# One instruction instead of two for converting, and for subtracting, each 16-block weight unit

## The chip, the cores and the metric

The kernel runs on one core of a Trainium2 chip. The metric is the device time of one execution in microseconds (us), the median of several runs. Besides the runs that are only timed there is one profiled execution; all rows below come from it.

## The reference

Two transformer blocks on 256 tokens of width 2048, all in float32. The first block:

```python
h = rmsnorm(x, pre_mix_g)
q_a, k_a, v_a, q_b, k_b, v_b, f_b = split(h @ w_in)
o_a = swa_sink_attention(q_a, k_a, v_a, sinks)        # 16 heads, window 128
o_b = forgetting_attention(q_b, k_b, v_b, log_sigmoid(f_b + b_forget))
x = x + rmsnorm(concat(rmsnorm(o_a), rmsnorm(o_b)) @ w_out)
u = causal_dwconv(rmsnorm(x) @ w_up, conv_w, conv_b)
x = x + rmsnorm((gelu(gate(u)) * val(u)) @ w_down)
```

The second block has a dilated and a block-sparse attention with 12 and 8 heads of 128, two gated branches, `w_out`, and an MLP `square(relu(h @ w_up)) @ w_down` of width 8192. The weights, some 460 MB, are read once.

## The kernel before, in words

**Split precision.** Every large product is made of float32 numbers that are split into a leading part and a residue, both of type float32r. A weight unit goes through three steps: SP issues loads into `raw`; ScalarE (ACT) converts `raw` to `whi`; VectorE (DVE) computes `wlo = raw - whi`. TensorE (PE) then multiplies `whi` by the leading part and the residue of the input (512 columns), and `wlo` by the leading part (256 columns).

**Units and tiles.** A unit is 16 blocks of 128 x 128 weights (14 in two of the `dn1` stages), that is 1 MB. It is loaded in two halves of 1024 columns. `raw` has 4 slots, each for one half; `whi` and `wlo` have 4 slots each, for whole units. In the stages with stationary weights (`pre`, `in1`, `out1`, `up1_*`, `dn1_*`, `out2`, `up2_*` and the last iteration of `dn2_3`) a block of weights is what PE loads, the input moves past it, and one output tile of 128 rows takes 16 blocks: one unit, 16 matmuls with `whi` and 16 with `wlo`. In `mix2` and the rest of `dn2_*` (`by_tokens`) the input is stationary and the weights move. `in2` has units of 12 blocks that are loaded and split in three pieces. There are 271 units with stationary weights among 459.

**The order around the split.** Every engine runs its own program in order, and semaphores tie them. `split` exists once for ACT (line 1337) and once for DVE (line 1662). `splits` (from `mtile`) calls it for the unit that lies AHEAD = 3 units before the one that PE begins on. In most tiles ACT first splits and then copies the half of the finished tile's bank to `tmp` (L1424); DVE first subtracts (L1681) and then reads the tile out (L1806, L1817 or L1843). What waits for what:

- SP loads into a slot of `raw` once `lo_done` says that DVE has subtracted the half that lay there (line 658): two units earlier.
- ACT converts once `landed` of the slot has come and `unit_used` says that PE is done with the unit that was in the slot of `whi`.
- DVE subtracts a half once `hi_done` has counted that half's conversion.
- PE waits for `lo_done` ahead of block 0 and ahead of block 8 of each unit, half by half.

```python
dve.wait_ge(hi_done, st.piece(it, k, half) + 1)
dve.tensor_tensor(wlo[:, slot, a * P:b * P], raw[:, h0 % RAW_SLOTS, 0:(b - a) * P],
                  whi[:, slot, a * P:b * P].bitcast(F32), ALU.subtract).then_inc(lo_done, 1)
```

**The stages that matter here.** `pre` has 3 units, and the norm of the input (`norm`, `fold`) is woven into it. `in1` has 8 iterations of 4 units: q of the window attention, q, k and v of the forgetting attention. Beside the 4 tiles each iteration carries the attention of the heads: scores (PE), maxima (DVE, L1898 and L1956/L1958), exponentials (ACT, L1438), reciprocals (DVE, L1971), scaling (ACT, L1445), transposes (PE, L1203), copies of the transposed probabilities to SBUF (DVE, L1975 and L1976), outputs (PE, `MB<-y,vN`), and og, aS and acc (DVE L1981, L1985, L1988; ACT L1516, L1517). The order of these steps among the tiles is written out in `STEPS["in1"]`. `up1_0` and `up2_0` begin with several tiles at once (`WIDE`), while the norm ahead of them is finished. A few units are split in halves at places of their own: the first of all, the fourth of `out1` (J0, K0, K1), and those of a stage that has a norm ahead of it (`NORM_BEFORE`).

Of the kernel before, what the change touches and what calls it, by code (L numbers as in the profile page):

```python
# [27 lines left out]
F32 = mybir.dt.float32  # L28
F32R = mybir.dt.float32r
ALU = mybir.AluOpType  # L30
ACT = mybir.ActivationFunctionType
AX = mybir.AxisListType

P = 128
# [28 lines left out]
RAW_SLOTS = 4  # L63
# [163 lines left out]
def build(nc, dram, out):  # L227
# [9 lines left out]
    with ctx:  # L237
        def sb(name, shape, dt=F32):
            return ctx.enter_context(nc.sbuf_tensor(name, shape, dt))

        def sem(name):
            return ctx.enter_context(nc.semaphore(name))


        raw = sb("raw", [P, RAW_SLOTS, UNIT * P // 2])
        whi = sb("whi", [P, W_SLOTS, UNIT * P], F32R)
        wlo = sb("wlo", [P, W_SLOTS, UNIT * P], F32R)
# [38 lines left out]
        def IN2_SLOT(j):  # L286
            return (2 * (ST["in2"].rbase % RAW_SLOTS) + j) % 8
# [12 lines left out]
        def by_tokens(st, it):  # L300

            return st.name == "mix2" or st.name in TOKENS and (st.name != TOKENS[-1] or it < 3)
# [5 lines left out]
        def depth(st, k):  # L308

            return MIX_UNITS[k][2] if st.name == "mix2" else 4  # L310

        def group_weights(tensor, slot, half, n):

            w = tensor[:, slot, 0:n * 4 * P].rearrange("p (k m n) -> p k m n", k=n, m=4)
            return w[:, :, 2 * half:2 * half + 2, :]

        def group_raw(slot, n):

            return raw[:, slot, 0:2 * n * P].rearrange("p (m k n) -> p k m n", m=2, k=n)

        def mix_block(f):

            row, col = divmod(f, 11)
            return 3 * row + col // 4, col % 4
# [58 lines left out]
        landed = [sem(f"landed{i}") for i in range(RAW_SLOTS)]  # L383
        landed8 = [sem(f"landed_in2_{i}") for i in range(8)]
        hi_done, lo_done = sem("hi_done"), sem("lo_done")
# [381 lines left out]
        def w0(v):  # L767

            return not isinstance(v, int) or v > 0
# [566 lines left out]
        def _(act):  # L1336
            def split(st, it, k, halves=(0, 1, 2)):

                slot = (st.ubase + k) % W_SLOTS
                u = st.u(it, k)  # L1340
                if w0(u - W_SLOTS + 1) and not (isinstance(it, int) and u < W_SLOTS):

                    act.wait_ge(unit_used, u - W_SLOTS + 1)
                if st.name == "in2":
                    dst = whi[:, slot, 0:3 * KPG * P].rearrange("p (k c n) -> p k c n", k=KPG, c=3)
                    for part in halves:
                        j = st.piece(it, k, part) - st.pbase

                        act.wait_ge(landed8[IN2_SLOT(j)], LANDED8[j])
                        act.activation(dst[:, :, part, :], raw8[:, IN2_SLOT(j), :].rearrange("p (k n) -> p k n", k=KPG),  # L1350
                                       ACT.Copy).then_inc(hi_done, 1)
                    return
                for half in [h for h in halves if h < 2]:
                    h0 = st.rbase + 2 * k + half
                    a, b = (0, st.half) if half == 0 else (st.half, st.blocks)

                    act.wait_ge(landed[h0 % RAW_SLOTS],
                                16 * (h0 // RAW_SLOTS + 1) + it * (16 * 2 * st.units // RAW_SLOTS))
                    if by_tokens(st, it):
                        act.activation(group_weights(whi, slot, half, depth(st, k)), group_raw(h0 % RAW_SLOTS, depth(st, k)),  # L1360
                                       ACT.Copy).then_inc(hi_done, 1)
                        continue
                    act.activation(whi[:, slot, a * P:b * P], raw[:, h0 % RAW_SLOTS, 0:(b - a) * P],  # L1363
                                   ACT.Copy).then_inc(hi_done, 1)

            def splits(st, it, p, last):
                for v in st.splits(p):
                    if v < st.units:
                        split(st, it, v)
                    elif not last:  # L1370
                        split(st, it + 1, v - st.units)
                    elif st.next:
                        split(st.next, 0, v - st.units)
# [287 lines left out]
        def _(dve):  # L1661
            def split(st, it, k, halves=(0, 1, 2)):

                slot = (st.ubase + k) % W_SLOTS
                if st.name == "in2":
                    h_w, l_w = (w[:, slot, 0:3 * KPG * P].rearrange("p (k c n) -> p k c n", k=KPG, c=3) for w in (whi, wlo))
                    for part in halves:
                        j = st.piece(it, k, part) - st.pbase
                        dve.wait_ge(hi_done, st.piece(it, k, part) + 1)
                        dve.tensor_tensor(l_w[:, :, part, :], raw8[:, IN2_SLOT(j), :].rearrange("p (k n) -> p k n", k=KPG),  # L1670
                                          h_w[:, :, part, :].bitcast(F32), ALU.subtract).then_inc(lo_done, 1)
                    return
                for half in [h for h in halves if h < 2]:
                    h0 = st.rbase + 2 * k + half
                    a, b = (0, st.half) if half == 0 else (st.half, st.blocks)
                    dve.wait_ge(hi_done, st.piece(it, k, half) + 1)
                    if by_tokens(st, it):
                        dve.tensor_tensor(group_weights(wlo, slot, half, depth(st, k)), group_raw(h0 % RAW_SLOTS, depth(st, k)),  # L1678
                                          group_weights(whi, slot, half, depth(st, k)).bitcast(F32), ALU.subtract).then_inc(lo_done, 1)
                        continue  # L1680
                    dve.tensor_tensor(wlo[:, slot, a * P:b * P], raw[:, h0 % RAW_SLOTS, 0:(b - a) * P],  # L1681
                                      whi[:, slot, a * P:b * P].bitcast(F32), ALU.subtract).then_inc(lo_done, 1)

            def splits(st, it, p, last):
                for v in st.splits(p):
                    if v < st.units:
                        split(st, it, v)
                    elif not last:
                        split(st, it + 1, v - st.units)
                    elif st.next:  # L1690
                        split(st.next, 0, v - st.units)
# [764 lines left out]
```

## Time and profile before

| | |
|---|---|
| median of 3 runs | 2538.33 us (2537.53 to 2539.14) |
| the profiled execution's own time | 2538.03 us |
| its span in the trace | 2536.2 us |
| granted TensorE clock | 1.00 over the whole span |
| DVE busy, ACT busy | 1709.6 us (67%), 1245.6 us (49%) |
| conversions of 1024 columns at L1363 | x478, 481.2 us |
| subtractions of 1024 columns at L1681 | x478, 583.8 us |
| DMA | 463.83 MB, mean 183 GB/s |

Times are microseconds from the start of the span. An engine's busy time is the time in which its instructions run; waiting for semaphores isn't in it. In the rows, `wlo<-raw,whi` is what is written and what is read, and `[0.77 <-ACT whi L1363]` is idle time of the engine just ahead of the instruction, with what ended it. PEld is TensorE's loading of weights, which overlaps PE. SPq is SP's queue.

### The profile page before, as it was taken

How to read it: one execution, taken by the hardware profiler on the slowest of the kernel's cores; microseconds unless marked ns; L12 is line 12 of the kernel's file. 1: busy time of each engine (PE TensorE's matmuls, PEld its weight loads, DVE VectorE, ACT ScalarE, POOL GpSimd, SP SyncE). 2: the span in 40 equal slices, each digit the busy share in tenths (PEclk: the TensorE clock that was granted, in tenths of full speed). 3: DMA queues.
4: the chain of work that ended last, by engine and by line, in shares of the span. 5: the costliest groups of instructions: out<-in, count | busy, mean ns of one | idle time of the engine just before them, and what ended most of it. 6: DMA issues, size and time to landing. Idle time of an engine off the chain costs nothing.

```text
span 2536.2 us, 40541 instructions
## 1 busy us (share of the span) xinstructions
PE 2516.3 (99%) x13898; PEld 2214.2 (87%) x13898; DVE 1709.6 (67%) x2710; ACT 1245.6 (49%) x2193; POOL 257.6 (10%) x298
## 2 busy tenths in 40 slices
PE   9999999999999999999999999999999999999999
PEld 7888888888888888889999988888888888888888
DVE  7778789966886788675555654447575574665664
ACT  6666555444444444556555554445454343443442
POOL 0000114311330233100000000001100000000000
PEclk9999999999999999999999999999999999999999
DMA  7454546656556556546555556655566555556564
GB/s 246 160 165 159 166 134 194 200 188 192 189 172 204 188 185 196 189 131 200 177 174 169 179 163 200 190 187 195 166 201 198 188 194 193 190 190 192 185 196 133
DMA packets 186983, 463.83 MB, mean 183 GB/s; under 512 B 17595, under 2 KB 45151, under 8 KB 186847
## 3 DMA queue, kind: packets, MB, share of 16 engines
q1 hardware_dynamic: 186174, 459.91, 56.7%
q0 software_dynamic: 672, 2.11, 0.3%
q8 instruction: 84, 1.38, 0.2%
q14 instruction: 53, 0.43, 0.1%
HBM read 459.81 MB, written 2.14 MB: 182 GB/s over the span
## 4 chain that ended last, share of the span: by engine, by line
PE 82%; DVE 9%; ACT 4%; issue 3%; DMA 1%; SPq 0%; POOL 0%; DVEq 0%; ACTq 0%; POOLq 0%
PE G L775 56%; PE SB L775 24%; DVE wlo L1681 3%; PE MB L775 2%; ACT y L1438 1%; DVE wlo L1670 1%; ACT whi L1363 1%; DVE y L1898 1%; DMA raw<-in_in 1%; DMA raw<-in_pre 0%; ACT y L1445 0%; PE SB L1284 0%; ACT whi L1350 0%; DVE og L1981 0%; ACT aS L1516 0%
## 5 line engine op out<-in xcount | busy, mean ns | idle before, releaser
L1681 DVE TENSOR_TENSOR wlo<-raw,whi 128x1024 fp32r<-128x1024 f32 (+1 forms) x542 | 652.2, 1243 | 82.8 <-ACT whi L1363 71.1
L1363 ACT ACTIVATE whi<-raw 128x1024 fp32r<-128x1024 f32 (+1 forms) x542 | 538.7, 1038 | 105.8 <-PE SB L775 42.8
L775 PE MATMUL SB<-whi,hS 128*128 128x512 f32 (+1 forms) x1856 | 549.2, 372 | 0.0
L775 PE MATMUL G<-hS,whi 128*128 128x512 f32 (+1 forms) x2240 | 544.1, 391 | 2.6 <-DVE wlo L1681 0.9
L775 PEld LDWEIGHTS G<-hS,whi 128*128 128x128 f32 x2240 | 407.7, 188 | 85.7 <-issue 3.4
L775 PE MATMUL G<-aS,whi 128*128 128x512 f32 (+1 forms) x1952 | 476.6, 390 | 1.0 <-DVE og L1806 0.7
L775 PEld LDWEIGHTS G<-aS,whi 128*128 128x128 f32 x1952 | 354.1, 188 | 67.6 <-DVE og L1806 1.2
L1424 ACT ACTIVATE tmp<-G 128x256 f32<-128x256 f32 x278 | 106.0, 382 | 618.1 <-PE G L775 618.1
L775 PEld LDWEIGHTS SB<-whi,hS 128*128 128x128 f32 x1856 | 344.4, 188 | 47.5
L1678 DVE TENSOR_TENSOR wlo<-raw,whi 128x1024 fp32r<-128x1024 f32 (+1 forms) x216 | 246.4, 1181 | 198.7 <-ACT whi L1360 198.2
L775 PE MATMUL SB<-wlo,hS 128*128 128x512 f32 (+1 forms) x928 | 343.5, 370 | 0.0
L1360 ACT ACTIVATE whi<-raw 128x1024 fp32r<-128x1024 f32 (+1 forms) x216 | 210.2, 1021 | 256.6 <-PE SB L775 208.1
L775 PEld LDWEIGHTS G<-hS,wlo 128*128 128x128 f32 x2208 | 287.8, 191 | 12.5
L775 PE MATMUL G<-hS,wlo 128*128 128x256 f32 x2208 | 294.4, 283 | 0.0
L775 PEld LDWEIGHTS G<-aS,wlo 128*128 128x128 f32 x1928 | 254.9, 191 | 13.7 <-DVE aS L1985 0.2
L775 PE MATMUL G<-aS,wlo 128*128 128x256 f32 x1928 | 261.0, 282 | 0.0
L775 PE MATMUL G<-whi,hS 128*128 128x384 f32 (+1 forms) x896 | 255.2, 356 | 1.3 <-DVE hS L2098 1.3
L1670 DVE TENSOR_TENSOR wlo<-raw,whi 128x512 fp32r<-128x512 f32 x240 | 151.4, 685 | 69.2 <-ACT whi L1350 68.8
L775 PEld LDWEIGHTS SB<-wlo,hS 128*128 128x128 f32 x928 | 174.3, 188 | 23.6
L775 PEld LDWEIGHTS G<-whi,hS 128*128 128x128 f32 x896 | 164.3, 188 | 13.4 <-DVE hS L2098 1.6
L775 PE MATMUL G<-wlo,hS 128*128 128x384 f32 (+1 forms) x448 | 156.9, 350 | 0.0
L1350 ACT ACTIVATE whi<-raw 128x512 fp32r<-128x512 f32 x240 | 134.2, 629 | 44.6 <-PE G L775 18.9
(208 smaller groups left out, 1938.0 us busy)
## 6 DMA issues: line engine op xcount, KB each, us to landing
raw<-in_up SPq DMA_DIRECT2D x304, 512.0 KB, 4.5
raw<-in_dn SPq DMA_DIRECT2D x160, 512.0 KB, 4.4
raw<-in_in SPq DMA_DIRECT2D x192, 256.0 KB, 3.2
raw<-in_in SPq DMA_DIRECT2D x64, 512.0 KB, 4.5
raw<-in_out SPq DMA_DIRECT2D x64, 512.0 KB, 4.5
raw<-in_mix SPq DMA_DIRECT2D x64, 512.0 KB, 4.2
raw<-in_dn SPq DMA_DIRECT2D x64, 448.0 KB, 3.8
raw<-in_mix SPq DMA_DIRECT2D x32, 384.0 KB, 3.8
```

What stands on the lines that cost most here:

```text
L775: return pe.matmul(o, w, m, start=start, stop=stop, skip_group_check=False)
L1350: act.activation(dst[:, :, part, :], raw8[:, IN2_SLOT(j), :].rearrange("p (k n) -> p k n", k=KPG), ACT.Copy).then_inc(hi_done, 1)
L1360: act.activation(group_weights(whi, slot, half, depth(st, k)), group_raw(h0 % RAW_SLOTS, depth(st, k)), ACT.Copy).then_inc(hi_done, 1)
L1363: act.activation(whi[:, slot, a * P:b * P], raw[:, h0 % RAW_SLOTS, 0:(b - a) * P], ACT.Copy).then_inc(hi_done, 1)
L1424: act.activation(tmp[:, st.bank(p), :], accumulator(st, it, p)[:, T:], ACT.Copy, scale=scale).then_inc(tmp_done, 1)
L1438: end = act.activation(probs[s][:, cols], probs[s][:, cols], ACT.Exp, bias=nm[:, m, n:n + 1], accum_out=den[:, s, n:n + 1])
L1670: dve.tensor_tensor(l_w[:, :, part, :], raw8[:, IN2_SLOT(j), :].rearrange("p (k n) -> p k n", k=KPG), h_w[:, :, part, :].bitcast(F32), ALU ...
L1678: dve.tensor_tensor(group_weights(wlo, slot, half, depth(st, k)), group_raw(h0 % RAW_SLOTS, depth(st, k)), group_weights(whi, slot, half, ...
L1681: dve.tensor_tensor(wlo[:, slot, a * P:b * P], raw[:, h0 % RAW_SLOTS, 0:(b - a) * P], whi[:, slot, a * P:b * P].bitcast(F32), ALU.subtract ...
L1898: end = dve.tensor_tensor_reduce(probs[s][:, o], bank[:, o], m, 1.0, LOWEST, ALU.add, ALU.max, mx[:, s, n:n + 1])
```

## The change

Where a unit's two halves are split together, and the stage isn't `by_tokens` or `in2`, ACT makes one ACTIVATE of 2048 columns (1792 in the 14-block stages) and DVE one TENSOR_TENSOR of as many. The loads, their semaphores and their sizes stay as they are. ACT waits for both halves' landings ahead of its instruction and raises `hi_done` by 2 at its end; DVE waits for the second count, and raises `lo_done` by 2 at its end. The places where a half stands alone keep two instructions. That makes 268 of the 271 units.

```diff
+        def both(st, it, k, halves):
+
+            a = (st.rbase + 2 * k) % RAW_SLOTS
+            return raw[:, a:a + 2, 0:st.half * P] if 0 in halves and 1 in halves and not by_tokens(st, it) else None
+
+        def two_pieces(tensor, st, slot):
+
+            return tensor[:, slot, 0:st.blocks * P].rearrange("p (h c) -> p h c", h=2)
...
+                source = both(st, it, k, halves)
+                if source is not None:
+                    for h0 in (st.rbase + 2 * k, st.rbase + 2 * k + 1):
+
+                        act.wait_ge(landed[h0 % RAW_SLOTS],
+                                    16 * (h0 // RAW_SLOTS + 1) + it * (16 * 2 * st.units // RAW_SLOTS))
+                    act.activation(two_pieces(whi, st, slot), source, ACT.Copy).then_inc(hi_done, 2)
                     return
...
+                source = both(st, it, k, halves)
+                if source is not None:
+                    dve.wait_ge(hi_done, st.piece(it, k, 1) + 1)
+                    dve.tensor_tensor(two_pieces(wlo, st, slot), source, two_pieces(whi, st, slot).bitcast(F32),
+                                      ALU.subtract).then_inc(lo_done, 2)
                     return
```

DVE, in the loop of `in1`, from the reciprocal of one head pair to the output of the tile before. Line numbers of the changed kernel are 5 to 23 higher. Before:

```order
L1971 RECIPROCAL rden<-den 128x4
L1676 ISA
L1681 TENSOR_TENSOR wlo<-raw,whi 128x1024
L1676 REGISTER_ALU
L1681 TENSOR_TENSOR wlo<-raw,whi 128x1024
L1803 REGISTER_ALU
L1843 SCALAR_TENSOR_TENSOR heads<-G,tmp 128x256
L1814 TENSOR_TENSOR heads<-heads,rsb 128x256
```

And now:

```order
L1994 RECIPROCAL rden<-den 128x4
L1692 ISA
L1693 TENSOR_TENSOR wlo<-raw,whi 128x2048
L1826 REGISTER_ALU
L1866 SCALAR_TENSOR_TENSOR heads<-G,tmp 128x256
L1837 TENSOR_TENSOR heads<-heads,rsb 128x256
```

The wait between the two halves is gone with the second instruction; what stands ahead of the subtraction and behind it is the same.

ACT, at the very start, from the last conversions of x (`hS`) to the third unit; `y<-x` are the squares of the first norm. Before:

```order
L1576 ACTIVATE hS<-x,pv 128x256 x4
L1363 ACTIVATE whi<-raw 128x1024 x2
L1579 ACTIVATE y<-x 128x1024 x2
L1363 ACTIVATE whi<-raw 128x1024 x2
L1579 ACTIVATE y<-x 128x1024 x2
```

And now:

```order
L1593 ACTIVATE hS<-x,pv 128x256 x4
L1368 ACTIVATE whi<-raw 128x2048
L1596 ACTIVATE y<-x 128x1024 x2
L1368 ACTIVATE whi<-raw 128x2048
L1596 ACTIVATE y<-x 128x1024 x2
```

Nothing changes its place. On PE and SP the instructions and their order are those of before.

## Rows read from the trace of the kernel before

**Rows 1.** The page, its first section: busy us, share, and count.
```profile
PE 2516.3 (99%) x13898; PEld 2214.2 (87%) x13898; DVE 1709.6 (67%) x2710; ACT 1245.6 (49%) x2193; POOL 257.6 (10%) x298
```

**Rows 2.** Busy time by stretch: length, then PE, PEld, DVE, ACT, POOL; clock, DMA, GB/s.
```profile
66.00:256.00 190.00, 189.85 (x1186) 159.35 (x1184) 151.13 (x394) 119.82 (x296) 3.24 (x6) 1.00 0.50 160
280.00:1100.00 820.00, 817.94 (x4711) 721.20 (x4711) 641.42 (x861) 390.31 (x588) 209.03 (x241) 1.00 0.59 186
```

**Rows 3.** Waits by pairs of engines, 66 to 250 us: total, times, longest.
```profile
ACT y L1438 <- DVE nm L1958: 25.9, 6, 4.4
ACT tmp L1424 <- PE G L775: 0.2, 1, 0.2
```

**Rows 4.** Timeline of in1: the copy of probabilities, and PE's output matmuls behind it.
```profile
92.27 0.55 DVE L1976 COPY y<-SB 128x384 f32<-128x384 f32 x1
93.05 0.66 PE L775 MATMUL MB<-y,vN 128*64 128x256 f32 x4
...
230.16 0.55 DVE L1976 COPY y<-SB 128x384 f32<-128x384 f32 x1
232.32 0.44 PE L775 MATMUL MB<-y,vN 128*64 128x256 f32 x2
...
257.39 0.88 PE L775 MATMUL MB<-y,vN 128*64 128x256 f32 x8 [1.54 <-DVE y L1976]
```

**Rows 5.** Groups of instructions by line and form: count, busy us, mean ns, idle before.
```profile
L1363 ACT ACTIVATE whi<-raw 128x1024 fp32r<-128x1024 f32 x478 | 481.2, 1051 | 102.8 <-PE SB L775 42.8 <-DMA raw<-in_up 25.2 <-PE G L775 17.3
...
L1678 DVE TENSOR_TENSOR wlo<-raw,whi 128x1024 fp32r<-128x1024 f32 x184 | 217.2, 1221 | 156.1 <-ACT whi L1360 155.6
...
L1363 ACT ACTIVATE whi<-raw 128x896 fp32r<-128x896 f32 x64 | 57.5, 945 | 3.0 <-DMA raw<-in_dn 2.5 <-issue 0.2
...
L1678 DVE TENSOR_TENSOR wlo<-raw,whi 128x768 fp32r<-128x768 f32 x32 | 29.2, 954 | 42.6 <-ACT whi L1360 42.6
```

**Rows 6.** Timeline of one iteration of in1: its four splits on ACT and DVE.
```profile
148.93 1.99 ACT L1363 ACTIVATE whi<-raw 128x1024 fp32r<-128x1024 f32 x2
...
150.01 2.36 DVE L1681 TENSOR_TENSOR wlo<-raw,whi 128x1024 fp32r<-128x1024 f32 x2 [0.77 <-ACT whi L1363]
...
154.28 2.00 ACT L1363 ACTIVATE whi<-raw 128x1024 fp32r<-128x1024 f32 x2
...
155.76 2.35 DVE L1681 TENSOR_TENSOR wlo<-raw,whi 128x1024 fp32r<-128x1024 f32 x2
...
162.82 1.99 ACT L1363 ACTIVATE whi<-raw 128x1024 fp32r<-128x1024 f32 x2
...
163.89 2.36 DVE L1681 TENSOR_TENSOR wlo<-raw,whi 128x1024 fp32r<-128x1024 f32 x2 [0.57 <-ACT whi L1363]
...
168.17 1.99 ACT L1363 ACTIVATE whi<-raw 128x1024 fp32r<-128x1024 f32 x2
...
170.01 2.35 DVE L1681 TENSOR_TENSOR wlo<-raw,whi 128x1024 fp32r<-128x1024 f32 x2
```

**Rows 7.** Timeline of the start: the second unit's split, and a later one.
```profile
15.73 2.50 DVE L1681 TENSOR_TENSOR wlo<-raw,whi 128x1024 fp32r<-128x1024 f32 x2 [0.19 <-ACT whi L1363]
...
15.92 1.06 ACT L1363 ACTIVATE whi<-raw 128x1024 fp32r<-128x1024 f32 x1 [0.22 <-DMA raw<-in_pre]
...
17.01 3.51 PEld L775 LDWEIGHTS G<-hS,whi 128*128 128x128 f32 x16 [0.35 <-DVE wlo L1681]
...
43.79 1.06 ACT L1363 ACTIVATE whi<-raw 128x1024 fp32r<-128x1024 f32 x1 [3.60 <-DMA raw<-in_in]
```

**Rows 8.** Timeline of up1_0, behind its wide start.
```profile
384.49 1.19 PE L775 MATMUL G<-hS,whi 128*128 128x512 f32 x4 [0.29 <-DVE upb L1806]
```

**Rows 9.** Timeline of up1_1: PE begins one tile and the next.
```profile
609.18 3.82 PE L775 MATMUL G<-hS,whi 128*128 128x512 f32 x16
...
614.75 3.82 PE L775 MATMUL G<-hS,whi 128*128 128x512 f32 x16
```

**Rows 10.** The page, its DMA issues: count, size, median us to landing.
```profile
raw<-in_up SPq DMA_DIRECT2D x304, 512.0 KB, 4.5
```

More of the change, by code:

```diff
@@ L1352, in split @@
                     return
+                source = both(st, it, k, halves)
[4 more added lines that the diff above has]
+                    act.activation(two_pieces(whi, st, slot), source, ACT.Copy).then_inc(hi_done, 2)
+                    return
                 for half in [h for h in halves if h < 2]:
@@ L1671, in split @@
                                           h_w[:, :, part, :].bitcast(F32), ALU.subtract).then_inc(lo_done, 1)
+                    return
+                source = both(st, it, k, halves)
[3 more added lines that the diff above has]
+                                      ALU.subtract).then_inc(lo_done, 2)
                     return
```

## The prediction

> **What bounds the kernel.** I read the page's busy shares first. PE is busy 2516.3 of 2536.2 us [rows 1]: only 20 us stand still, so cheaper work on DVE or ACT can win 20 us at the very most, while anything that makes PE wait adds in full. The question is therefore where PE is held by DVE and ACT, or nearly so. The stretches answer it: from 280 to 1100 us PE is full (817.94 of 820) while DVE has a fifth and ACT half of the time free, and so it is in `in1` by the look of it (189.85 of 190, DVE 151) [rows 2].
>
> The table of waits contradicts that for `in1`. Between 66 and 250 us ACT waits for DVE's maxima 25.9 us, six times over 4 us, but for PE's tiles only once, 0.2 us [rows 3]. In a stage that PE sets, ACT would wait for the end of every tile. So DVE and ACT go round in a loop of their own here, each waiting for the other, and PE only keeps up with it. The timeline shows both periods: the copy L1976 stands at 92.27 and, five iterations later, at 230.16, so that the loop of DVE and ACT takes (230.16 - 92.27) / 5 = 27.58 us; PE's matmuls that read the copy stand at 93.05 and 232.32, which makes 27.85 us an iteration [rows 4]. The distance from the start of the copy to those matmuls grows from 0.78 to 2.16 us, of which the copy itself takes 0.55. PE is the slower one by 0.27 us an iteration and has nearly nothing in hand; at 257.39 us it waits 1.54 us for that same copy [rows 4]. This stage is where the change will be decided.
>
> **The price of one instruction.** DVE, by the same operation in the other stages: 1221 ns for 1024 columns and 954 for 768 [rows 5], so (1221 - 954) / 256 = 1.04 ns a column, and 1221 + 1024 x 1.04 = 2289 ns for 2048. I take 2.29 us; the bounds are 2.2 and the 2.36 of a pair [rows 6]. ACT: 1051 and 945 ns, 0.83 ns a column [rows 5], so 1051 + 1024 x 0.83 = 1.90 us, against 1.99 for a pair [rows 6]; bounds 1.85 and 1.99. The saving is 0.07 us on DVE and 0.09 on ACT a unit, over 268 units some 43 us of busy time; PE's matmuls hide all of it except where DVE or ACT lead, and there it is counted below.
>
> The Trainium skill, "VectorE: DVE Perf Modes", section "The TRN2 errata", gives (N+151)/0.96 ns for an fp32 tensor_tensor, which would be an estimate of 2291 ns for 2048 columns. By that page the term would stay as it is.
>
> **The price of the handover.** Before, DVE began on the first half while ACT converted the second: 150.01 against ACT's start at 148.93, 1.08 later. Now it can begin only when ACT is done with both, 1.90 + 0.03 later. In the iteration of rows 6:
> - First split: ACT starts at 148.93, ends at 150.83, DVE runs from 150.87 to 153.16 instead of to 152.37: +0.79.
> - Second: ACT starts at 154.28; DVE wasn't waiting, since it came to the split only at 155.76. From the first split it comes at 156.55, ACT ends at 154.28 + 0.79 + 1.90 = 156.97, DVE at 159.29 instead of 158.11: +1.18 in sum.
> - Third: behind maxima and exponentials, again a wait (0.57 before): +0.79, in sum 1.97.
> - Fourth: ACT starts at 168.17 + 1.97 = 170.14 and ends at 172.04; DVE comes at 170.01 + 1.97 = 171.98: +0.06, less the 0.07 saved.
> The loop grows by 2.0 us to 29.6, and PE, with 27.85 of its own, must wait for the copy in every iteration. From the copy at 65 us (PE waits there already) to the one at 257 us (it waits there too) lie 7 iterations: **7 x 2.0 = 14 us**. Bounds: 7 x 1.1 = 8 if only the two splits with a wait lose, and less than full; 7 x 2.4 = 17.
>
> The Trainium skill, "Perfetto Trace Analysis", section "Optimizing Scalar/DVE Operations", speaks against this change: where ScalarE and VectorE aren't saturated but cause bubbles on other engines, instructions should rather be broken up. DVE is busy 151 of 190 us here [rows 2], and the one bubble that it causes grows; by that rule the sum would be a loss, as worked out here.
>
> **The start.** The second unit's halves land apart; ACT converts the second from 15.92 on, 0.22 after having waited for it, and PE waited for the first half's subtraction at 17.01 [rows 7]. Now ACT can start only at 15.92, ends at 17.82, and DVE at 20.1: PE begins 3.1 us later. The third unit is ready in time. Of the 3.1 some 0.4 is won back at the first norm, where PE waited. But the loads of the first ten units are on the path too: at 43.79 ACT had stood 3.60 us for a landing [rows 7], and a slot's load now starts when both halves are subtracted. From issue to landing takes 4.5 us [rows 10]; for two that start together I take 5.6 for the later one (bounds 4.5, and twice the transfer beside another pair, 7). Each use of a slot on this path adds 0.8 to 1.4, and it passes twice before PE needs the tile that hangs on it (1.4 for the sixth unit, 1.6 for the eighth, whose landing is the one at 43.79); two handovers, 0.8 and 0.4, follow in the first attention. In all 3.1 - 0.4 + 1.4 + 1.6 + 0.8 + 0.4 = **6.9 us** by 65 us; bounds 3 (only the second unit counts) and 9.
>
> **The other stages.** PE takes 614.75 - 609.18 = 5.57 us a tile [rows 9]; three units ahead are 16.7 us, less 1.90 + 0.03 + 2.29 for the split some 12, and the handover's 0.8 vanishes in it. The slots of `raw` form the tightest ring: load 5.6, ACT 1.9, DVE 2.3, and up to 1.0 behind the convolution, 9.8 to 10.8 us for two units, where PE needs 11.1. It holds. Behind `up1_0`'s wide start DVE's queue held PE at 384.49 [rows 8]: a unit's split stands ahead of that read-out in DVE's program and now ends 0.8 later, so +0.8. I take 1.2 for the same place of `up2_0` (one more load is behind in it) and 0.3 for the start of `out1`: **2.3 us** in all, bounds 0 and 5. `in2`, `mix2` and the rest of `dn2` keep their instructions, and the 3 units ahead cover their borders; without that lead each border would cost a handover's 0.8.
>
> **Sum.** 14 + 6.9 + 2.3 = 23 us at the middle; since slack that I overlooked could only cut these terms, I go 1 lower: the profiled execution (2538.0, of which 2536.2 is the span) becomes 2560, and its time is within 0.3 us of the median 2538.3. **2560 us, +0.9%.** This case's own range: 8 + 3 + 0 = 11 to 17 + 9 + 5 = 31, that is 2549 to 2569.
>
> **Rivals.**
> 1. *The loop has slack that I don't see, and only the start loses.* For it: PE is busy 189.85 of 190 us in `in1`. Against: no wait for PE by ACT [rows 3]. Then +3 to +7, 2541 to 2545 us. Chance 0.09, of which 0.04 within 0.2%.
> 2. *The ring of `raw` breaks.* If two loads that start together took 7 us and more, the ring would be 7 + 1.9 + 2.3 + 1.0 = 12.2 us against 11.1, and the 88 units of `up1` would cost 0.5 us each, less 12 us in hand, beside the loss above: 2560 + 44 - 12 = 2592 us. For it: ACT waited 25.2 us for loads of `raw<-in_up` [rows 5]. Against: single landings of 4.5. Chance 0.06.
> 3. *Faster: the fuller instructions shorten DVE's and ACT's loop.* Place: `in1`; price: 4 x (0.07 + 0.09) = 0.6 us less an iteration, at most the PE waits that DVE ends, so some 4 us: 2534. It decides if DVE reaches the split over 1.9 us after ACT began it. Rows 6 have that only in the fourth of four (1.84), so little speaks for it. The Trainium skill, "Perfetto Trace Analysis", same section, says that grouping into larger operations can improve throughput if the engine is saturated; by that rule this rival would win. Chance 0.03.
> 4. *No effect to be measured*, for whatever reason, the start included: 0.04, about 2538.
>
> **How the numbers follow.** About 0.2% (5 us) is what a measurement of this kernel can tell from no change. Forecast 0.78; rivals 0.09, 0.06, 0.03 and 0.04. Slower by over 0.2%: 0.78 + 0.05 + 0.06 = 0.89. Within 0.2%: 0.04 + 0.04 = 0.08. Faster: 0.03. The range reaches from 2544, so that the upper part of rival 1 lies in it, to 2571, 2 beyond the forecast's own end for a term that I sized too small. It leaves out rivals 2, 3 and 4 and the rest of rival 1, 0.17, and little of the forecast.
>
> **What the profile after would show.** Right: L1976 at a period of 29.6 us; a wait of about 1.7 us for it on PE in nearly each of `in1`'s iterations; PE's first wait some 3 us longer; subtractions of 2.29 and conversions of 1.90 us; `in1` over 20 us later at its end, and the rest as long as before to within 3 us. Wrong: `in1` with a period of 27.85, or ACT waiting for `raw<-in_up` in most units with PE idle between 600 and 750 us, or DVE needing less than 2.2 us.

## The result, and the profile after

The changed kernel takes **2571.46 us** (median of 3 runs, 2568.24 to 2573.32) against 2538.33 before: a ratio of 1.0129, 95% interval 1.0116 to 1.0143. It is 33 us slower where 22 were forecast, and lies half a microsecond above the range. Its profiled execution has a span of 2569.7 us, 33.5 more than before, and that difference is what the traces below account for.

The page, busy time and the two new groups:

```profile
PE 2524.3 (98%) x13898; PEld 2218.7 (86%) x13898; DVE 1680.5 (65%) x2442; ACT 1223.5 (48%) x1925; POOL 298.1 (12%) x298
...
L1693 DVE TENSOR_TENSOR wlo<-raw,whi 128x2048 fp32r<-128x2048 f32 (+1 forms) x268 | 609.5, 2274 | 230.7 <-ACT whi L1368 217.7
L1368 ACT ACTIVATE whi<-raw 128x2048 fp32r<-128x2048 f32 (+1 forms) x268 | 505.8, 1887 | 187.5 <-DMA raw<-in_up 62.4
```

DVE is busy 29 us less and ACT 22 us less than in [rows 1] and the table of before, as they should be, and the kernel is slower. Of DVE's 230.7 us of idle time ahead of the subtraction 217.7 end with ACT's conversion. GpSimd (POOL), which the change doesn't touch, is busy 298.1 instead of 257.6 us.

**The loop of `in1`.** One handover, in the timeline from 163 us:

```profile
163.49 0.55 DVE L1999 COPY y<-SB 128x384 f32<-128x384 f32 x1
...
164.09 0.88 PE L784 MATMUL MB<-y,vN 128*64 128x256 f32 x8 [0.91 <-DVE y L1999]
...
164.92 1.90 ACT L1368 ACTIVATE whi<-raw 128x2048 fp32r<-128x2048 f32 x1
...
166.92 2.29 DVE L1693 TENSOR_TENSOR wlo<-raw,whi 128x2048 fp32r<-128x2048 f32 x1 [1.70 <-ACT whi L1368]
```

The durations are the forecast ones, 1.90 and 2.29 us. But DVE starts 2.00 us after ACT, not 1.93: 0.10 lies between ACT's end and DVE's start. PE now waits 0.91 us for the copy; in 66 to 256 us of the kernel before it was busy 189.85 of 190 us [rows 2]. The copy L1999, as in [rows 4]:

```profile
73.72 0.55 DVE L1999 COPY y<-SB 128x384 f32<-128x384 f32 x1
...
103.67 0.55 DVE L1999 COPY y<-SB 128x384 f32<-128x384 f32 x1
...
253.02 0.55 DVE L1999 COPY y<-SB 128x384 f32<-128x384 f32 x1
...
282.31 0.55 DVE L1999 COPY y<-SB 128x384 f32<-128x384 f32 x1
```

(253.02 - 103.67) / 5 = 29.87 us an iteration, against 27.58 before: +2.29. Waits by pairs of engines, 75 to 270 us:

```profile
ACT y L1455 <- DVE nm L1981: 27.1, 6, 4.6
ACT aS L1533 <- DVE og L2004: 24.9, 13, 2.1
DVE wlo L1693 <- ACT whi L1368: 24.2, 20, 1.7
PE MB L784 <- DVE y L1999: 11.9, 13, 1.0
```

As in [rows 3], ACT waits for DVE and DVE for ACT. PE's wait for the copy is new and comes 13 times.

**The start.** PE and then the other two engines, 14 to 30 us:

```profile
15.93 1.09 PE L784 MATMUL G<-hS,whi 128*128 128x512 f32 x4
20.30 6.53 PE L784 MATMUL G<-hS,whi 128*128 128x512 f32 x16 [3.27 <-DVE wlo L1693]
26.66 2.06 PE L784 MATMUL G<-hS,wlo 128*128 128x256 f32 x16
28.56 1.09 PE L784 MATMUL SB<-hS,whi 128*128 128x512 f32 x4
...
17.95 2.29 DVE L1693 TENSOR_TENSOR wlo<-raw,whi 128x2048 fp32r<-128x2048 f32 x1 [2.47 <-ACT whi L1368]
...
15.93 1.91 ACT L1368 ACTIVATE whi<-raw 128x2048 fp32r<-128x2048 f32 x1 [1.43 <-DMA raw<-in_pre]
```

PE begins the second tile at 20.30 instead of 17.01 [rows 7], 3.3 us late as forecast (3.1). What wasn't forecast is the length of the tile: 28.56 - 20.30 = 8.26 us, where tiles take 5.57 [rows 9]. The stretches show why (length, then PE, PEld, DVE, ACT, POOL; clock, DMA, GB/s):

```profile
15.00:20.00 5.00, 2.03 (x13) 1.50 (x11) 2.53 (x3) 4.07 (x4) 0.00 (x0) 0.91 0.81 320
20.00:25.00 5.00, 4.70 (x11) 3.74 (x12) 4.73 (x4) 3.43 (x3) 0.00 (x0) 0.50 0.65 204
25.00:30.00 5.00, 5.00 (x31) 4.44 (x31) 2.41 (x4) 3.19 (x4) 0.00 (x0) 0.91 0.65 219
```

The granted clock was 0.50 from 20 to 25 us (1.2 instead of 2.4 GHz), after PE had been busy for only 2.03 of the 5 us ahead of it. Before it was 1.00 here.

**`up1_0`.** Its first two late places, on PE and on ACT, 410 to 456 us:

```profile
413.50 1.20 PE L784 MATMUL G<-hS,whi 128*128 128x512 f32 x4 [1.20 <-DVE upb L1829]
...
450.31 3.92 PE L784 MATMUL G<-hS,whi 128*128 128x512 f32 x16 [0.96 <-DVE upb L1829]
...
418.43 1.91 ACT L1368 ACTIVATE whi<-raw 128x2048 fp32r<-128x2048 f32 x1 [4.17 <-DMA raw<-in_up]
...
451.08 1.92 ACT L1368 ACTIVATE whi<-raw 128x2048 fp32r<-128x2048 f32 x1 [4.54 <-DMA raw<-in_up]
```

The wait of [rows 8] has grown from 0.29 to 1.20 us, and a second one has come 37 us later, behind units whose loads are late.

**Where the 33.5 us come from.** How much later than before the same instruction starts, at five places, for this kernel and all experiments; the copy's period beside it. "First copy" and "last copy" are the copy at 64.61 and 256.79 us of before; the other columns are the same instruction of GpSimd's program, in `out1` (351.14 before), `up1_1` (604.76) and `in2` (1412.20); the last is the difference of the spans.

```
                     first  last   out1   up1_1  in2    end    period
changed kernel        9.1   25.5   27.9   31.3   30.3   33.5   29.87
e1_not_start          4.7   21.1   23.7   27.3   26.4   30.2   29.87
e2_not_start_in1      0.2    2.0    3.5    7.2    7.3   10.7   27.58
e3_only_in1           4.3   18.8   20.9   20.9   20.2   20.3   29.87
e4_quiet             -0.4   -0.4   -0.4   -0.1   -0.6    0.5   27.59
e5_late_wait          3.6   22.5   25.5   27.6   26.6   28.4   30.22
e6_act_grouped        7.5   23.8   26.9   31.2   30.2   32.9   29.85
e7_dve_grouped        6.3   25.2   27.1   28.8   28.5   30.8   30.23
e8_filler             5.9   22.3   24.6   27.8   27.2   31.0   29.86
e9_waits_only         8.4   27.2   30.9   35.6   35.2   37.7   30.22
e10_in1_odd          -0.1   11.0   12.5   12.8   11.9   11.9   29.29
e11_in1_even          4.0    7.4    8.7    8.7    7.8    7.8   28.15
e12_only_start        6.4    6.5    6.5    6.8    7.3    7.3   27.59
e13_finer             0.5   -0.4   -0.3   -0.3   -1.0   -1.0   27.45
```

For the changed kernel: 9.1 up to the first copy, 16.4 in seven iterations, 2.3 at the border to `out1` and in it, 3.4 in `up1_0`, then nothing until 1100 us, 1.0 back, and 3.2 from `in2` to the end: 2.2 at the start of `up2_0`, and 1.0 at the start of the last iteration of `dn2_3`, where the stage goes back to stationary weights. The 16.4 are not all `in1`'s own. From the first to the last copy `e3_only_in1` loses 14.5 and `e2_not_start_in1`, with `in1` ungrouped, 1.8: the first units of `out1` are split in the last iteration of `in1`.

**The end of `in1`.** For the last copy PE waits longest, and the clock falls a second time:

```profile
282.91 1.55 PE L784 MATMUL MB<-y,vN 128*64 128x256 f32 x8 [5.06 <-DVE y L1999]
```

```profile
280.00:285.00 5.00, 2.09 (x11) 1.40 (x12) 4.48 (x18) 1.86 (x8) 0.00 (x0) 0.69 0.61 210
285.00:290.00 5.00, 5.00 (x21) 4.23 (x21) 1.99 (x4) 3.28 (x8) 0.00 (x0) 0.63 0.35 105
```

Before, the same wait was 1.54 us [rows 4], and the clock stayed at 1.00. The matmuls from that one up to the next transposes take 7.60 us instead of 4.95 (282.91 to 290.51, before 257.39 to 262.34), 2.6 us more, which accounts for the 2.3 up to the column `out1`. In the kernels without a fall of the clock there (`e4_quiet`, `e12_only_start`, `e13_finer`) that column exceeds the one before it by 0.1 at most; in those with one, by 1.3 to 3.7.

### The profile page after: what moved, and what is told of

It is laid out like the page before. It is cut to its first block, busy times and chain, and to the rows that moved or that the text cites. A ratio compares the mean times of both kernels' runs of the same rounds, so it can differ in the third digit from the quotient of the medians.

```text
span 2569.7 us, 40361 instructions
## 1 busy us (share of the span) xinstructions
PE 2524.3 (98%) x13898; PEld 2218.7 (86%) x13898; DVE 1680.5 (65%) x2442; ACT 1223.5 (48%) x1925; POOL 298.1 (12%) x298
## 4 chain that ended last, share of the span: by engine, by line
PE 82%; DVE 7%; ACT 5%; issue 4%; DMA 2%; SPq 0%; ACTq 0%; DVEq 0%; POOL 0%
PE G L784 55%; PE SB L784 24%; ACT whi L1368 3%; PE MB L784 2%; DVE wlo L1693 2%; ACT y L1455 1%; DVE wlo L1687 1%; DMA raw<-in_up 1%; DVE y L1921 1%; DMA raw<-in_pre 0%; DMA raw<-in_in 0%; PE SB L1293 0%; ACT y L1462 0%; ACT whi L1359 0%; DVE og L2004 0%
## 5 line engine op out<-in xcount | busy, mean ns | idle before, releaser
L1693 DVE TENSOR_TENSOR wlo<-raw,whi 128x2048 fp32r<-128x2048 f32 (+1 forms) x268 | 609.5, 2274 | 230.7 <-ACT whi L1368 217.7
L1368 ACT ACTIVATE whi<-raw 128x2048 fp32r<-128x2048 f32 (+1 forms) x268 | 505.8, 1887 | 187.5 <-DMA raw<-in_up 62.4
L1701 DVE TENSOR_TENSOR wlo<-raw,whi 128x1024 fp32r<-128x1024 f32 (+1 forms) x216 | 246.4, 1182 | 198.6 <-ACT whi L1377 198.2
L1377 ACT ACTIVATE whi<-raw 128x1024 fp32r<-128x1024 f32 (+1 forms) x216 | 210.2, 1021 | 256.5 <-PE SB L784 208.0
```

Of the source, the lines that this page charges most:

```text
L1368: act.activation(two_pieces(whi, st, slot), source, ACT.Copy).then_inc(hi_done, 2)
L1693: dve.tensor_tensor(two_pieces(wlo, st, slot), source, two_pieces(whi, st, slot).bitcast(F32), ALU.subtract).then_inc(lo_done, 2)
```

## Experiments

Three accounts stood against each other: H, the handover (DVE begins only when everything has been converted, ACT only when everything has landed); P, something in the long instructions themselves, such as GpSimd standing still beside them; R, loads that start in pairs, which would cost in every stage. Where no other kernel is named, an edit is to the changed kernel.

### Which stages lose

`e1_not_start` leaves the units of `pre` in halves:

```diff
-            return raw[:, a:a + 2, 0:st.half * P] if 0 in halves and 1 in halves and not by_tokens(st, it) else None
+            return raw[:, a:a + 2, 0:st.half * P] if st.name != "pre" and 0 in halves and 1 in halves and not by_tokens(st, it) else None
```

> Grouped everywhere but in the first stage (pre). Theory S (start: later subtraction plus the clock that fell to 0.50 while TensorE waited): the copy at the first attention of in1 comes at 65.2 to 66.5 us as before, not at 74.3, the granted clock of 20 to 30 us is 1.00 again, and the time is 7 to 9 us below the changed kernel, 2562 to 2565. Rival (the start's loss is absorbed later, as in1's half iterations wait for DVE anyway): the time stays within 3 us of the changed kernel.

Measured: 2567.88 us, ratio 1.0116 (1.0099 to 1.0132), 3.6 below the changed kernel; the clock is 1.00 from 0 to 60 us. Neither case: the first copy is at 69.34, 4.7 us late, because the first units of `in1` delay its first attention by themselves. Leaving out the start thus gives back half of the start's loss.

`e2_not_start_in1` has `st.name not in ("pre", "in1")` at that place.

> Grouped everywhere but in pre and in1. Theory L (a loop of ScalarE and VectorE sets the pace of in1, and the grouped pair lengthens it by 2.3 us per iteration): the copy's period in in1 is 27.6 again, and the time falls by the 16 to 18 us of in1 against the kernel that leaves out pre alone: 2544 to 2548, 6 to 9 above the kernel before, from the first units of up1_0 and up2_0. Rival R (loads that start in pairs cost in every stage): more than 12 above the kernel before.

Measured: 2548.68 us, ratio 1.0041 (1.0027 to 1.0055). The period is 27.58 again and 19.2 us are gone against `e1_not_start`. 10.6 us stay, above what I expected: 3.5 up to `out1`, 3.8 in `up1_0`, 3.4 from `in2` on. From `up1_1` to `in2` nothing is lost, which speaks against R; the sum misses R's 12 by little, so the places matter, not the sum. Of the 3.5 up to `out1`, 1.8 come in the last iteration of `in1`, and 1.4 behind its last copy, where the clock is 0.66 from 260 to 265 us.

`e3_only_in1` has `st.name == "in1"`.

> Grouped in in1 alone. Theory L: period of the copy 29.9 us, the time 16 to 18 above the kernel before (2554 to 2557), and TensorE waits for the copy in every half iteration as in the changed kernel. Rival (in1's lost time needs the late start too, or is given back in up1_0): under 10 above.

Measured: 2558.51 us, ratio 1.008 (1.0063 to 1.0097), 20.4 above before; period 29.87. 2 us above my estimate, which had left out the first attention (4.3 late) and came to it only for the loop.

`e12_only_start` has `st.name == "pre"`.

> Grouped in pre alone (three units). The changed kernel is 3.6 us above the one that leaves out pre only. Theory S: the second tile starts 3.3 us later, the granted clock falls to 0.50 in 20 to 25 us, and 3 to 5 us are left at the end (2541 to 2543), with the copy at 65 us 4 to 5 us late. Rival (the start is absorbed, since in1 in its old form has room): under 1.5 us.

Measured: 2542.95 us, ratio 1.0019 (1.0009 to 1.0028); the first copy is 6.4 late, the clock 0.50 from 20 to 25 us. In this execution nothing of it is absorbed later (7.3 at the end), but it was the slowest of ten, 2.3 us above their median. By the medians the start costs 5.0 us alone, and 3.6 on top of the rest.

`e4_quiet` groups only where every unit is early: `st.name not in ("pre", "in1", "out1", "up1_0", "up2_0")`.

> Grouped only in the stages where every unit is ready long before TensorE wants it (not in pre, in1, out1, up1_0, up2_0). Theory L+S+P (start, loop of in1, first units of the up stages): within 1.5 us of the kernel before (2537 to 2540). Rival R (loads in pairs, grouping as such): 5 us or more above. Rival G (shorter sums of DVE and ACT time help): 2 us or more below.

Measured: 2539.61 us, ratio 1.0006 (0.9996 to 1.0015): no difference. In `up1_1`, `up1_2`, `dn1`, `out2` and the other `up2` stages the grouping costs nothing and, although it saves DVE and ACT their 0.07 and 0.09 us a unit there, it brings nothing either. R and the hope for shorter sums both fall. The one place that does lose in its trace is the start of the last iteration of `dn2_3`, where PE waits 0.8 us for DVE's read-out: the lateness goes from -0.6 in `in2` to 0.5 at the end.

### Wait or instruction

`e5_late_wait` is the kernel before, where DVE waits for the second conversion ahead of its first subtraction:

```diff
-                    dve.wait_ge(hi_done, st.piece(it, k, half) + 1)
+                    both_here = 0 in halves and 1 in halves and not by_tokens(st, it)
+                    dve.wait_ge(hi_done, st.piece(it, k, 1 if both_here else half) + 1)
```

> The kernel before with one thing changed: DVE's first half subtraction waits until ACT has converted both halves. No instruction is longer, nothing is grouped. Theory H (the handover is the cost): the copy's period in in1 goes from 27.6 to 29.9 us or a little more, as 2.10 us lie between the start of ACT's pair and DVE's instead of 1.08, and the time is 28 to 38 us above the kernel before. Theory P (GpSimd held by the 2.29 us subtraction, loads in pairs, or length as such is a large part): the rows of GpSimd keep 1.0 and 1.2 us and the time is under 25 above the kernel before.

Measured: 2566.68 us, ratio 1.0113 (1.0096 to 1.013), 28.7 above before, with instructions as short as before. Period 30.22. The timeline:

```profile
160.44 2.00 ACT L1363 ACTIVATE whi<-raw 128x1024 fp32r<-128x1024 f32 x2
...
162.46 2.36 DVE L1682 TENSOR_TENSOR wlo<-raw,whi 128x1024 fp32r<-128x1024 f32 x2 [1.73 <-ACT whi L1363]
```

2.02 us from ACT's start to DVE's, against 2.00 in the changed kernel: the same loss in `in1`, made by a wait alone.

`e9_waits_only` adds the other wait: ACT's first conversion waits for both landings too.

```diff
+                    ahead = [h0 + 1] if half == 0 and 1 in halves and not by_tokens(st, it) else []
+                    for h in [h0] + ahead:
+                        act.wait_ge(landed[h % RAW_SLOTS],
+                                    16 * (h // RAW_SLOTS + 1) + it * (16 * 2 * st.units // RAW_SLOTS))
```

> The kernel before with all the waits of the change and none of its instructions: ACT converts the first half only when both loads have landed, DVE subtracts the first only when both are converted. Theory H (with the loads in it): the time is that of the changed kernel or up to 4 us above it (2570 to 2576), and the first units of up1_0, where e5_late_wait lost 0.8 us and e6_act_grouped 3.0, lose 2 us or more. Rival I (what is missing from e5_late_wait to the changed kernel is the length of ACT's instruction, not its wait for the second load): under 2568 and up1_0 loses under 1.3.

Measured: 2574.46 us, ratio 1.014 (1.0123 to 1.0157). All the waits of the change without its instructions are no better than the change. `up1_0` loses 35.6 - 30.9 = 4.7 us where `e5_late_wait` lost 27.6 - 25.5 = 2.1 (the expectation says 0.8, and 3.0 for `e6_act_grouped`; by the table it is 2.1 and 4.3). H holds and Rival I falls. The start shows the same: by the first copy `e5_late_wait` loses 3.6 us, with the clock at 1.00 from 15 to 30, and `e9_waits_only` 8.4, with the clock at 0.66 from 20 to 25. ACT and PE in `up1_0`:

```profile
455.03 2.01 ACT L1365 ACTIVATE whi<-raw 128x1024 fp32r<-128x1024 f32 x2 [5.06 <-DMA raw<-in_up]
...
454.75 1.43 PE L775 MATMUL G<-hS,whi 128*128 128x512 f32 x5 [1.68 <-DVE upb L1809]
```

In `e5_late_wait` the same stretch has each half converted when it lands:

```profile
444.61 1.06 ACT L1363 ACTIVATE whi<-raw 128x1024 fp32r<-128x1024 f32 x1 [2.94 <-DMA raw<-in_up]
447.22 1.06 ACT L1363 ACTIVATE whi<-raw 128x1024 fp32r<-128x1024 f32 x1 [1.55 <-DMA raw<-in_up]
```

Where loads are late, what counts is the time from the second landing to the end of its conversion: 1.05 us with halves, 1.90 or 2.0 with the wait for both.

`e6_act_grouped` sets DVE's `source` to `None`: ACT converts 2048 columns in one instruction, DVE subtracts in two.

> ACT converts 2048 columns in one instruction, DVE subtracts in two of 1024. Theory H: the handover is that of the changed kernel (1.90 + 0.1 us), DVE 0.1 us longer; time within 4 us of the changed kernel (2570 to 2576). Theory P (GpSimd held by a long DVE instruction): acc and aS on GpSimd fall back from 1393 and 1703 ns to 1005 and 1182, and the first units of up1_0 and up2_0 win 3 us or more back: 2565 to 2568.

Measured: 2570.13 us, ratio 1.0124 (1.0107 to 1.014), as H says. `e7_dve_grouped` is the reverse.

> ACT converts in two instructions, DVE subtracts 2048 columns in one. Theory H: the handover is 1.99 + 0.1 us, so 0.1 more than in the changed kernel for each subtraction that waits; period of the copy in in1 30.2, time 2 to 5 us above the changed kernel (2573 to 2577). Theory P: GpSimd's acc and aS stay at 1.4 and 1.7 us. Rival A (ACT's long instruction is what hurts, since something waits for it behind the conversion): 5 us or more below the changed kernel.

Measured: 2567.84 us, ratio 1.0113 (1.0097 to 1.013). The period is the 30.2 expected, the time 5 us too low, since this kernel waits for no second landing: its start and `up1_0` lose 6.3 and 1.7 us, those of `e6_act_grouped` 7.5 and 4.3. It is 3.6 us below the changed kernel, short of Rival A's 5, and `e9_waits_only` has ACT's second wait without its long instruction and is slow all the same. The handovers of the two, `e6_act_grouped` first:

```profile
163.26 1.90 ACT L1368 ACTIVATE whi<-raw 128x2048 fp32r<-128x2048 f32 x1
165.19 2.36 DVE L1704 TENSOR_TENSOR wlo<-raw,whi 128x1024 fp32r<-128x1024 f32 x2 [1.63 <-ACT whi L1368]
```

```profile
163.14 1.99 ACT L1380 ACTIVATE whi<-raw 128x1024 fp32r<-128x1024 f32 x2
165.23 2.29 DVE L1693 TENSOR_TENSOR wlo<-raw,whi 128x2048 fp32r<-128x2048 f32 x1 [1.79 <-ACT whi L1380]
```

Between ACT's end and DVE's start lie 0.03 us where ACT alone is grouped, and 0.10 where DVE alone is. So the 0.10 belongs to DVE's grouped instruction. It starts 0.07 later and is 0.07 shorter, and `e6_act_grouped` has the period of the changed kernel (29.85 and 29.87): where DVE waits, grouping saves it nothing at all.

GpSimd's groups, of the changed kernel, of `e6_act_grouped` and of `e7_dve_grouped`:

```profile
L549 POOL TENSOR_TENSOR aS<-og,aS 128x256 f32 (+1 forms) x41 | 70.5, 1719 | 6.2 <-POOL aS L547 5.1
```

```profile
L549 POOL TENSOR_TENSOR aS<-og,aS 128x256 f32 (+1 forms) x41 | 48.6, 1185 | 6.2 <-POOL aS L547 5.1
```

```profile
L549 POOL TENSOR_TENSOR aS<-og,aS 128x256 f32 (+1 forms) x41 | 71.8, 1752 | 6.2 <-POOL aS L547 5.1
```

GpSimd does stand longer beside DVE's long instruction, but the kernel with the slow GpSimd is the faster one in `up1_0`. P explains GpSimd's 40 us of busy time, and one small part of the loss: at the first norm PE waits 1.45 us for GpSimd instead of 0.39, about 1.1 us of the start (shown in the last section), and `e6_act_grouped` doesn't have that.

### The account of the loop, split by split

In each iteration DVE stood waiting for units 1 and 3 before the change ([rows 6] show unit 3 first, then 0, 1 and 2), not for 0 and 2. With the handover at 2.00 us the account is 2.00 - 1.08 - 0.07 = 0.85 each for the first two, and 0.45 and 0.09 for the others, to which DVE came 1.48 and 1.84 us after ACT had begun. `e10_in1_odd` groups `in1`'s units 1 and 3 alone (`st.name == "in1" and k % 2 == 1`):

> Grouped in in1 alone, and there only the units 1 and 3 of each iteration, for which DVE stood waiting (0.57 and 0.77 us) before. By the handover 1.90 + 0.10 - 1.08 = 0.92 us late, 0.07 saved: 0.85 each, so DVE's and ACT's loop goes from 27.6 to 29.3 us; the copy's period 29.3 and the time 12 to 16 us above the kernel before (2550 to 2554). If the prediction's account by splits is wrong and each of the four costs the same: period 28.8, 8 to 10 above.

Measured: 2549.83 us, ratio 1.0045 (1.0028 to 1.0062). The copy:

```profile
93.86 0.55 DVE L1999 COPY y<-SB 128x384 f32<-128x384 f32 x1
...
240.32 0.55 DVE L1999 COPY y<-SB 128x384 f32<-128x384 f32 x1
```

Period 29.29: +1.71 for 1.70 by the account. `e11_in1_even` (`k % 2 == 0`):

> Grouped in in1 alone, and there only the units 0 and 2, to which DVE came 1.48 and 1.84 us after ACT had begun, without a wait. By the account 1.90 + 0.10 - 1.48 - 0.07 = 0.45 for one and 0.10 for the other: loop 28.1 us, 0.3 to 0.5 an iteration above the kernel before, time 3 to 6 above (2541 to 2544). If each split costs the same: as e10_in1_odd.

Measured: 2546.71 us, ratio 1.0034 (1.0022 to 1.0047).

```profile
96.80 0.55 DVE L1999 COPY y<-SB 128x384 f32<-128x384 f32 x1
...
237.55 0.55 DVE L1999 COPY y<-SB 128x384 f32<-128x384 f32 x1
```

Period 28.15: +0.57 for 0.54. The time is 3 us above my estimate, because the first copy is already 4.0 late: it is these units, not 1 and 3, that delay the first attention. 1.71 + 0.57 = 2.28, the whole of the 2.29.

`e13_finer` goes the other way from the kernel before: in `in1`, for units 1 and 3, the first half in two quarters.

```diff
+                    if st.name == "in1" and k % 2 == 1 and half == 0:
+                        act.activation(whi[:, slot, 0:4 * P], raw[:, h0 % RAW_SLOTS, 0:4 * P],
+                                       ACT.Copy).then_inc(hi_q, 1)
+                        act.activation(whi[:, slot, 4 * P:8 * P], raw[:, h0 % RAW_SLOTS, 4 * P:8 * P],
+                                       ACT.Copy).then_inc(hi_done, 1)
+                        continue
```

(and DVE likewise, its first quarter behind `hi_q`).

> The kernel before with the opposite edit: in in1, for the units 1 and 3 of each iteration, the first half is converted and subtracted in two quarters of 512 columns, so that DVE can start about 0.6 us after ACT instead of 1.08. A quarter of 512 costs DVE about 0.69 us (1221 - 512 x 1.04), so 0.16 more for the pair; net 0.3 us less for each of the two waiting subtractions. Theory L2 (DVE and ACT alone set the pace of in1 before, TensorE follows with no time of its own): period of the copy 27.0 us, and the time 4 to 5 us below the kernel before (2533 to 2534). Theory E (TensorE's own work takes as long, 27.6 us, so that the loss begins at zero and nothing is to be gained): period 27.6, within 1 us of the kernel before.

Measured: 2537.19 us, ratio 0.9996 (0.9987 to 1.0005): no difference. Period 27.45. DVE starts 0.65 us after ACT, but then waits 0.18 for the second half's conversion, so the loop gains 0.13 us an iteration and not 0.6. PE's output matmuls behind the copy at 92.57, the one at 202.23 four iterations later, and the last one:

```profile
93.54 0.88 PE L776 MATMUL MB<-y,vN 128*64 128x256 f32 x8
...
204.95 0.88 PE L776 MATMUL MB<-y,vN 128*64 128x256 f32 x8
...
256.98 0.88 PE L776 MATMUL MB<-y,vN 128*64 128x256 f32 x8 [0.63 <-DVE y L1991]
```

That is (204.95 - 93.54) / 4 = 27.85 us an iteration, what [rows 4] gave for the kernel before, although the copy comes every 27.4 in this stretch. The faster loop doesn't make PE faster: only PE's wait for the last copy shrinks, from 1.54 to 0.63 us, and so a loop at 27.0 could have brought no more than those 0.63. Theory E is right in that PE has a time of its own, and L2 falls.

### The clock

`e8_filler` puts four fp32 matmuls into a free bank ahead of `pre`'s second tile:

```diff
+                if st.name == "pre" and p == 1 and a == 0:
+                    for _ in range(4):
+                        mm(SB[3][:, 0:T], pv[:, 0:P], pv[:, 0:T], True, True)
```

> The changed kernel with four fp32 matmuls of TensorE into a free bank put into its wait of 3.27 us ahead of the second tile of pre. Theory C (the clock fell since TensorE stood still, and costs 2.6 us): the granted clock from 20 to 30 us is 1.00, the second tile takes 5.7 instead of 8.26 us, and the time is 1 to 3.5 us below the changed kernel (the start of in1 absorbs some of it). Rival (the loads of the first ten units set the start, whatever the clock): clock 1.00 but the copy at 74.3 stays within 0.5 us, and the time with it.

Measured: 2568.77 us, ratio 1.012 (1.0103 to 1.0137), 2.7 below the changed kernel. Its stretch from 20 us on, and the tile:

```profile
20.00:25.00 5.00, 4.94 (x26) 4.27 (x27) 4.70 (x5) 3.20 (x3) 0.00 (x0) 1.00 0.68 216
```

```profile
16.77 1.89 PE L784 MATMUL SB<-pv 128*128 128x256 f32 x8
20.06 3.94 PE L784 MATMUL G<-hS,whi 128*128 128x512 f32 x16 [1.39 <-DVE wlo L1697]
23.84 2.08 PE L784 MATMUL G<-hS,wlo 128*128 128x256 f32 x16
25.75 1.09 PE L784 MATMUL SB<-hS,whi 128*128 128x512 f32 x4
```

At clock 1.00 the tile takes 25.75 - 20.06 = 5.69 instead of 8.26 us, and the first copy comes 3.2 us earlier. The matmuls are useless work in a wait, but they show the clock's price. The time by itself would not: the changed kernel's three executions lie 5 us apart.

## Why the prediction was right or wrong

The direction, the main place and the mechanism were right; the sum of 23 us was 10 too small. The step that failed is the sizing of what lies outside the loop: 6.9 + 2.3 = 9.2 us for the start and the borders of the stages, where 9.1 + 7.9 were measured, and 1.8 more that `out1`'s units add to `in1`'s last iteration.

- **Instruction prices, 2.29 and 1.90 us:** right (2293 and 1912 ns at the median), and worth nothing outside the loop, as `e4_quiet` shows. Inside it DVE's 0.07 is lost again by its later start.
- **What bounds `in1`:** the loop of DVE and ACT for the change, right, and PE's 27.85 us right too. PE keeps 27.85 in `e13_finer`, where the loop is shorter; in the changed kernel it waits for the copy twice an iteration, 0.9 and 1.0 us, and 29.87 - 27.85 = 2.0.
- **The loop, 7 x 2.0 = 14:** 16.4, of which `in1`'s own units make 14.5 (`e3_only_in1`). That this is so near to 14 is luck. An iteration costs 2.29 and not 2.0, since DVE starts 0.10 behind ACT's end and not 0.03, in all four splits (0.28 of the missing 0.29); but in the last of the seven `in1`'s units cost only 0.9, not a full 2.0. The other 1.8 are those of `out1`, to which the sum gave 0.3 in all. `e5_late_wait`, `e10_in1_odd` and `e11_in1_even` show the mechanism and its parts.
- **The start, 6.9:** it was 9.1 by the first copy. The second unit's delay was right (3.3 for 3.1). Missing was the clock, 8.26 - 5.69 = 2.6 us on one tile, which `e8_filler` gives back; and the first norm, where 0.4 was to be won back, cost about 1.1 more behind GpSimd. The term of the later loads and first handovers, 1.4 + 1.6 + 0.8 + 0.4 = 4.2, has the size of what `e3_only_in1`, without `pre`, loses there, 4.3. Whether it is made up as forecast was not tried, but that units 0 and 2 make it (`e11_in1_even`, 4.0). The parts don't simply add: `pre` alone costs 6.4 by the first copy, `in1` alone 4.3, both together 9.1.
- **The other stages, 2.3:** the term that failed most. They cost 2.3 at `out1`, 3.4 in `up1_0` and 3.2 from `in2` on, 7.9 net of the 1.0 won back. I had counted one handover at one place of each border, and had written that the rest would stay within 3 us. In `up1_0` I counted only DVE's wait for ACT, and not that ACT itself waits for the later of two landings just where loads are late: `e5_late_wait` has the first alone and loses 2.1 there, `e9_waits_only` has both and loses 4.7. At `out1` I did not count the clock: PE's wait for the last copy grew from 1.54 to 5.06 us, and the clock of 0.69 and 0.63 behind it cost 2.6. The 3.2 were not taken apart by runs of their own; 1.0 of it, at the last iteration of `dn2_3`, is a border that I had held to be covered by the 3 units ahead; `e4_quiet` loses 1.0 at it too.
- **The ring of `raw`:** holds, as forecast. PE is busy 688.6 of 690 us from 440 to 1130, the quiet stages cost nothing, and rival 2 falls. Rivals 1, 3 and 4 fall with the loop's growth of 2.29 us an iteration.
- **The rule against the change**, in the Trainium skill, "Perfetto Trace Analysis", section "Optimizing Scalar/DVE Operations": where ScalarE and VectorE are not saturated but cause bubbles on others, breaking instructions up may let work finish sooner. The traces agree for grouping (+33 us). They don't show the reverse gain: one step finer brings nothing that can be measured (`e13_finer`, ratio 0.9996), since PE's own 27.85 us then set the pace.

No version beats both kernels. The nearest, `e4_quiet`, groups only in the quiet stages, and is as fast as the kernel before.

## What to carry to other kernels

Two engines that hand a piece of work to each other are a pipeline, and its first stage's latency is the size of the piece. Grouping saves a fixed cost per instruction (0.07 and 0.09 us here) and adds the whole first half to the handover (0.92 us), so ask first whether the consumer stands waiting for the producer: where it does, the loss is paid in full in each round; where three units of lead lie between them, neither loss nor gain is seen. Count the producer's own wait too: one instruction over two transfers waits for the later one and then works on both. And look at what else a longer wait starts: here it lowered TensorE's clock at two places, by an estimate from the two places some 5 of the 33 us.

## What the runs showed of the hardware that was not expected

- **The clock.** After PE had waited 3.27 us for the second unit, having been busy 2.03 of 5 us, it was granted 0.50 of its clock for the next stretch, and one tile cost 2.6 us more, nearly the length of the wait again. It came in `e12_only_start` too (0.50 from 20 to 25 us), and not in `e1_not_start` (1.00), where PE is busy 5.00 of 5 us from 15 to 20. It fell again behind the wait of 5.06 us at the end of `in1` (0.69 and 0.63 in 280 to 290 us), and not behind the waits of 0.9 and 1.0 us in each iteration of `in1`.
- **GpSimd beside a long VectorE instruction.** The first norm's `pow`, 1.54 us before, took 2.61. Before, and in the changed kernel:

```profile
27.12 1.54 POOL L2253 TENSOR_TENSOR rs<-ms,nhalf 128x2 f32<-128x2 f32 x1 [26.27 <-DVE ms L2091]
```

```profile
32.05 2.28 DVE L1693 TENSOR_TENSOR wlo<-raw,whi 128x2048 fp32r<-128x2048 f32 x1
32.28 2.61 POOL L2276 TENSOR_TENSOR rs<-ms,nhalf 128x2 f32<-128x2 f32 x1 [31.43 <-DVE ms L2114]
...
34.94 0.71 PE L784 MATMUL SB<-cs,rs 128*128 128x128 f32 x4 [1.45 <-POOL rs L2276]
```

It ends 0.56 us after DVE's subtraction (34.33 and 34.89), and PE waits 1.45 us for it instead of 0.39. The mean of `aS` rose from 1186 to 1719 ns, and fell back to 1185 when DVE's instruction alone was halved (`e6_act_grouped`). The Trainium skill, "SBUF — State Buffer", section "Who interferes with whom", says that a VectorE instruction with two inputs in SBUF contends with a GpSimd instruction that reads SBUF, that this contention is an exclusive lock, and that the order of issue decides who blocks. The rows agree: DVE's instruction began first, and GpSimd's ended behind it.
- **The start of a grouped subtraction.** DVE starts 0.02 to 0.03 us after ACT's end where its own instruction has 1024 columns, whether ACT's had 1024 (162.44 and 162.46 in `e5_late_wait`'s rows) or 2048 (165.16 and 165.19 in `e6_act_grouped`'s), and 0.10 after it where its own has 2048 (165.13 and 165.23 in `e7_dve_grouped`'s, 166.82 and 166.92 in the changed kernel's). Whether the length does it or the access to two slots at once was not tried.
